# Value rows as the stationary tile with results turned back, and the order inside an attention step

## Chip, cores and metric

The kernel runs on one core of one Trainium2 chip. The metric is the device time of one execution in microseconds (us). The engines are named as the profile names them: PE (TensorE matmul), PEld (its weight load), DVE (VectorE), ACT (ScalarE), POOL (GpSimd) and SP (the queue that starts most transfers).

## What is computed

A two-layer encoder trunk runs over 768 token rows: a prompt of 512 and a sample of 256, which never see each other. Each layer adds three things to the residual: a token mixer, a cross attention on a memory, and a convolution feed-forward. The change touches the token mixer's two self-attentions (8 heads of 64 each) and the output product after them. Cut to that:

```python
def token_mixer(h, ...):
    qa, ka, va, qb, kb, vb = jnp.split(h @ w_in, cuts, axis=-1)
    oa, _ = banded_attention(rope(qa), rope(ka), va, WINDOW_A, S, sink)   # 8 query heads, 2 key/value heads
    oa = rms_norm(oa.reshape(n, S, D_A), g_oa)
    ob = dilated_mixture(rope(qb), rope(kb), vb)                          # 8 heads
    ob = rms_norm(ob.reshape(n, S, D_B), g_ob)
    return jnp.concatenate([oa, ob], axis=-1) @ w_out
# inside an attention, for one block of 128 queries and one head:
    p = jnp.exp(s - m[..., None])
    den = jnp.sum(p, axis=-1)
    o = jnp.einsum('nkgqs,nskd->nqkgd', p, v) / den
```

## The kernel before, in words

All products run in two-part arithmetic: each operand is split into a rounded high part and the low rest, both in a reduced 32-bit format, and a product is high x high + high x low + low x high, so three matmuls where one would stand.

The mixer's attention is cut into *units*: one tile of 128 queries (`t`, 0 to 5) and one head. There are three stages. Stage A is the banded attention, 48 units with two or three blocks of 128 keys (tiles 1 and 2 have three, tiles 0, 3, 4 and 5 two). B0 and B1 are the dilated attention, heads 0 to 3 and 4 to 7, 24 units each, with four key blocks for prompt tiles and two for sample tiles. That is 112 + 80 + 80 = 272 pairs of unit and key block in a layer.

A unit goes through these items: `score` (PE, queries x keys into one of two banks), `softmax` (DVE, one custom operation that masks and takes the maximum), `exp` (ACT), `t probs` (PE turns each 128x128 block of probabilities with an identity; ACT then casts the high part out of the bank, DVE subtracts for the low part), `value` (PE). Four units make a group. When the group's last `value` is done, `gather` (ACT copies, DVE adds the two halves) and `normalise` (DVE) write 256 columns of the residual buffer.

In `value` the turned probabilities are the stationary tile. For each key block there are two matmuls: the high probabilities against high and low value columns together (128 columns move), and the low probabilities against the high ones (64 columns move). The key lines are:

```python
mm(PS[:, bank, o:o + 2 * hd], PT[:, i % 2, 0, b * P:(b + 1) * P],
   rows.rearrange("p s c -> p (s c)"), b == 0, False)
ins = mm(PS[:, bank, o:o + hd], PT[:, i % 2, 1, b * P:(b + 1) * P],
         rows[:, 0, :], False, b == nb - 1)
```

The order of all work is one hand-written list, `plan_layer`, which every engine walks in order, doing the items that concern it and waiting on semaphores. `paired_items` makes the attention steps: step n holds the scores, softmax and exp of pair n, the turning of pair n-1's probabilities, and at its end the values of pair n-1. Between exp and values stands *side work* that keeps PE occupied: the input products of the next stage (`qkv`, six matmuls of 256 columns each) with `raw` and `prep` (ACT scales them out of the bank, DVE applies the rotary tables in four operations, and `t qk` turns the result) during A and B0, and the first half of the output product (`outa`) during B1.

After B1 the second half of the output product runs in pieces `out` of nine matmuls of 512 columns. Turnings of the memory (`t mem`), of the mixer's result (`t out`) and of the new residual (`t cross`) stand between the pieces. On DVE the same stretch has `rstd ob` (13 small operations for the root of the mean square), `scale mem` (a memory tile times its gain), `add` and `part`. Then the memory's value product (`memv`) begins, whose banks must first have been read by `add`.

PE is called through the helper `mm`, so every matmul has line 829 and every turning line 881.

## Time and profile before

| | us |
|---|---|
| median of 3 runs | 2220.79 |
| lowest, highest | 2220.66, 2221.88 |
| the profiled execution's own time | 2221.51 |
| its span, first to last instruction | 2219.7 |
| PE busy | 2156.4 |
| DVE busy | 1098.3 |
| POOL busy | 941.9 |
| ACT busy | 631.2 |

Matmuls are pipelined, and one matmul's recorded time is longer than the distance to the next, so what one costs is read from the starts of runs of them, not from its mean duration. Busy time of DVE and ACT can be read as it stands.

### The profile page before, as it was taken

What the parts mean: (1) busy time and instruction counts of PE and PEld (TensorE: products, weight loads), DVE (VectorE), ACT (ScalarE), POOL (GpSimd) and SP (SyncE); (2) the same over time, 40 slices, a digit from 0 to 9 for tenths busy, and PEclk for the clock granted to TensorE, in tenths of its full rate; (3) what the DMA queues carried; (4) which work ended last, traced back from release to release, by engine and by line L of the source; (5) the groups of instructions that cost most, each with busy time, mean ns of one, the idle gap of its engine ahead of it and who ended that gap; (6) DMA issues with size and microseconds to landing.
All of it is one profiled execution on the core that took longest, in us unless ns stands there. A gap on an engine that the chain in (4) does not pass through costs nothing. (4 is left out here: it accounts for less than half of the span.)

```text
span 2219.7 us, 36514 instructions
## 1 busy us (share of the span) xinstructions
PE 2156.4 (97%) x13528; PEld 2000.6 (90%) x13528; DVE 1098.3 (49%) x2170; ACT 631.2 (28%) x1562; POOL 941.9 (42%) x1090
## 2 busy tenths in 40 slices
PE   7999999999999999999999999999999999999997
PEld 7989888997999899899898998889989989998996
DVE  4575756336554155235355666553465432451453
ACT  3455464324311011001044554633442100110012
POOL 3312213542455455555442222236235555564554
PEclk9999999999999999999999999999999999999999
DMA  6201022221122112212241000222111212212222
GB/s 219 75 20 30 30 77 86 68 66 39 49 66 66 64 60 66 66 57 66 67 152 39 30 30 30 86 76 86 39 48 59 66 60 64 66 57 66 66 62 90
DMA packets 41892, 144.86 MB, mean 65 GB/s; under 512 B 4784, under 2 KB 5040, under 8 KB 41520
## 3 DMA queue, kind: packets, MB, share of 16 engines
q1 hardware_dynamic: 33792, 118.12, 16.9%
q10 hardware_dynamic: 7984, 25.11, 3.2%
q8 instruction: 83, 1.36, 0.3%
q14 instruction: 33, 0.27, 0.0%
HBM read 133.78 MB, written 9.44 MB: 65 GB/s over the span
## 5 line engine op out<-in xcount | busy, mean ns | idle before, releaser
L779 POOL CAST w_hi<-w_landed_tile 128x1024 fp32r<-128x1024 f32 x216 | 227.5, 1053 | 1241.2 <-PE ps L829 1229.7
L783 POOL TENSOR_TENSOR w_lo<-w_landed_tile,w_hi 128x256 fp32r<-128x256 f32 x864 | 706.6, 848 | 17.3
L829 PE MATMUL ps<-x_turned,w_hi 128*128 128x384 f32 x3072 | 659.4, 335 | 1.9 <-DVE regions L1532 1.9
L829 PE MATMUL ps<-w_hi,x_turned 128*128 128x256 f32 (+1 forms) x2304 | 547.3, 319 | 7.2 <-ACT scratch L1285 7.2
L829 PEld LDWEIGHTS ps<-x_turned,w_hi 128*128 128x128 f32 x3072 | 541.2, 188 | 3.4 <-issue 3.2
L829 PEld LDWEIGHTS ps<-w_hi,x_turned 128*128 128x128 f32 x2304 | 388.1, 191 | 30.0 <-ACT scratch L1285 4.9
L829 PE MATMUL ps<-x_turned,w_lo 128*128 128x384 f32 x1536 | 390.1, 334 | 0.0
L829 PE MATMUL ps<-w_hi,regions 128*128 128x512 f32 (+1 forms) x1312 | 375.0, 369 | 0.3 <-POOL w_lo L783 0.3
L829 PE MATMUL ps<-w_lo,x_turned 128*128 128x256 f32 (+1 forms) x1152 | 357.1, 310 | 0.0
L829 PEld LDWEIGHTS ps<-x_turned,w_lo 128*128 128x128 f32 x1536 | 277.5, 188 | 0.0
L829 PEld LDWEIGHTS ps<-w_hi,regions 128*128 128x128 f32 x1312 | 238.8, 188 | 42.4 <-POOL w_lo L783 0.7
L1335 ACT ACTIVATE scratch<-scratch 128x768 f32<-128x768 f32 x44 | 37.3, 848 | 827.1 <-DVE scratch L1602 827.1
L829 PE MATMUL ps<-w_lo,regions 128*128 128x512 f32 (+1 forms) x656 | 241.7, 368 | 0.0
L829 PEld LDWEIGHTS ps<-w_lo,x_turned 128*128 128x128 f32 x1152 | 220.6, 191 | 8.6
L1591 DVE TENSOR_TENSOR rows<-ps,rows 128x768 f32<-128x768 f32 x44 | 42.1, 957 | 303.2 <-PE ps L829 295.1
L1619 DVE TENSOR_TENSOR x_residual<-ps,x_residual 128x512 f32 (+1 forms) x72 | 48.8, 691 | 246.9 <-PE ps L829 246.9
L829 PEld LDWEIGHTS ps<-regions,probs_turned 128*128 128x128 f32 x1280 | 158.9, 191 | 7.9 <-DVE probs_turned L1441 1.9
L1251 ACT CAST probs_turned<-ps 128x256 fp32r<-128x256 f32 (+2 forms) x240 | 97.8, 449 | 238.6 <-PE ps L881 238.6
L829 PE MATMUL ps<-regions,probs_turned 128*128 128x128 f32 (+2 forms) x1280 | 158.8, 269 | 2.3 <-DVE probs_turned L1441 1.8
L1303 ACT ACTIVATE probs<-probs,minus_maxima 128x256 f32<-128x256 f32 (+2 forms) x240 | 139.1, 588 | 19.4 <-DVE minus_maxima L1497 18.4
L829 PEld LDWEIGHTS ps<-w_lo,regions 128*128 128x128 f32 x656 | 123.6, 188 | 20.4
L1436 DVE SCALAR_TENSOR_TENSOR x_turned<-ps,gain_columns_of_layer,x_turned 128x512 fp32r<-128x512 f32 (+1 forms) x128 | 74.0, 612 | 116.1 <-ACT x_turned L1247 116.1
(93 smaller groups left out, 2052.2 us busy)
## 6 DMA issues: line engine op xcount, KB each, us to landing
w_landed_tile<-weights_dram SPq DMA_DIRECT2D x216, 512.0 KB, 3.5
x_hbm<-x_residual ACTq DMA_DIRECT2D x2, 3072.0 KB, 13.9
x_residual<-x_hbm ACTq DMA_DIRECT2D x4, 1536.0 KB, 8.0
rows<-mem_in_dram ACTq DMA_DIRECT2D x8, 512.0 KB, 4.3
scratch<-mem_in_dram ACTq DMA_DIRECT2D x8, 512.0 KB, 5.0
x_residual<-x_in_dram SPq DMA_DIRECT2D x9, 256.0 KB, 8.5
gain<-gains_dram ACTq DMA_DIRECT2D x3, 512.0 KB, 15.3
out<-x_residual SPq DMA_DIRECT2D x3, 512.0 KB, 4.2
```

Of the source, the lines that this page charges most:

```text
L779: nc.gpsimd.tensor_copy(W_HI[:, s, :], W_IN[:, s, :]).then_inc(w_rounded, 1)
L783: ins = nc.gpsimd.tensor_tensor(W_LO[:, s, c], W_IN[:, s, c], W_HI[:, s, c].bitcast(F32), ALU.subtract)
L829: ins = pe.matmul(dst, lhsT, rhs, start=start, stop=stop, skip_group_check=True)
L1251: nc.scalar.copy(hi, src).then_inc(hi_done, 1)
L1303: nc.scalar.activation(p, p, ACT.Exp, bias=NB[:, col:col + 1], scale=-1.0, accum_out=DEN[:, col:col + 1]).then_inc(exp_done, 1)
L1335: nc.scalar.activation(gelu[b], gate[b], ACT.Gelu).then_inc(gelu_done, 1)
L1436: nc.vector.scalar_tensor_tensor(lo, src, gain_column(it), hi.bitcast(F32), ALU.mult, ALU.subtract).then_inc(lo_done, 1)
L1591: nc.vector.tensor_tensor(halves(gs), g, halves(RSROW), ALU.mult).then_inc(conv_step, 1)
L1619: nc.vector.tensor_tensor(x, PS[:, t, :], x, ALU.add).then_inc(down_added, 1)
```

## The change

Four things change. (1) `value` becomes `values`, done once for a group of four units: the value block (high and low columns side by side, 128 in all) is the stationary tile and the turned probabilities of two units move, 256 columns, first the high ones and then the low ones. The result lies with head columns on the partitions, so it is copied out of its bank by ACT (`take`), turned back by PE in four 128x128 blocks (`t heads`), and from there `gather`'s old copy and add put it into the residual buffer. To share a stationary tile, a group of B0 and B1 is now two heads by two tiles, no longer four heads of one tile. (2) In a step, `t probs` of the pair ahead now stands first, then the scores; on DVE the low parts thus come ahead of softmax. `values` still stands at the end of the step, in every second step; `t heads` falls in the middle of the next step's side work; `normalise` is one step later. (3) The probabilities have room for four units in high and low form. The low part lies in a buffer that shares its space with `rows` (for A and B0) or in a dead region (for B1). So the statistics' `rstd mem` moves from A to B1. The results to turn back lie in `rows`, or for B1 in `scratch`, so memory tile 2 is loaded, scaled and turned after B1, with tile 3. (4) In the output pieces `t mem`, `t out` and `t cross` therefore shift: `scale mem 2` now stands behind `rstd ob`, and the four `t cross` pairs one piece later, while `part` stays behind the same piece.

The core of the diff:

```diff
+    for t0, m, j, u in product(range(0, NT, 2), range(2), range(2), range(2)):
+        out.append((t0 + j, 2 * m + u) + stream(t0 + j))
...
+        step += [("t", "probs") + u for u in back]
         step += [("score",) + u for u in two]
         done = pairs[n - 2] if n > 1 else None
         full = None
         if done and (done[1] + 2) % GROUP[done[0]] == 0:
-            full = ("gather", done[0], done[1] // GROUP[done[0]])
+            full = (done[0], done[1] // GROUP[done[0]])
+            step.append(("take",) + full)
         step += [("softmax",) + u for u in two]
-        step += [("t", "probs") + u for u in back]
-        if full:
-            step += [full, ("normalise",) + full[1:]]
-        step += [("exp",) + u for u in two]
...
-        step += [("value",) + u for u in back]
+        exps = [("exp",) + u for u in two]
+        step += (exps[:1] + [("t", "heads") + full] + exps[1:]) if full else exps
...
+        if last:
+            step += normalised_items(last)
+        last = full
+        if back and back[1][1] % GROUP[back[1][0]] == GROUP[back[1][0]] - 1:
+            step.append(("values", back[1][0], back[1][1] // GROUP[back[1][0]]))
...
+def normalised_items(group):
+
+    stage, g = group
+    out = [("normalise", stage, g)]
+    if stage == "A" and g + 1 < len(units("A")) // GROUP["A"]:
+        out.append(("sink", "A", g + 1))
+    if stage == "B1" and g % 2:
+        out += [("square", "ob1", g - 1), ("square", "ob1", g)]
+    return out
+
+
+def beside(step, side):
+
+
+    at = [n for n, it in enumerate(step) if it[:2] == ("t", "heads")] or \
+        [n for n, it in enumerate(step) if it[0] in ("value", "values")] or [len(step)]
+    first = len(side)
+    if at[0] < len(step) and step[at[0]][0] == "t":
+        first = 2 if len(side) > 3 else 1
+    return step[:at[0]] + flat(side[:first]) + step[at[0]:] + flat(side[first:])
...
-    for step, (k, half) in zip(beside, product(range(KD // 2, KD), range(2))):
+    side = [last[1:] + [("memload", 2, TURNED), ("memload", 3, TURNED)], turn[2:3], turn_items("out", 6), turn[3:4]]
+    side += [turn_items("out", 7) + [("rstd", "ob"), ("unspill", 1)]]
+    side += [[("scale", "mem", 2), turn[4]], turn[5:6], []]
+    items += last[:1] + turn[:2]
+    for step, (k, half) in zip(side, product(range(KD // 2, KD), range(2))):
         items += [("out", 0, k, half)]
...
-    turn = [[]] + [turn_items("cross", k) for k in range(4)] + [[("part", t) for t in range(NT)]]
-    for step, (k, half) in zip(turn + [[]] * 2, product(range(KD // 2, KD), range(2))):
+    side = [[("scale", "mem", 3), turn[6]], turn[7:]] + [turn_items("cross", k) for k in range(4)]
+    side[5] = side[5] + [("part", t) for t in range(NT)]
+    for step, (k, half) in zip(side + [[]] * 2, product(range(KD // 2, KD), range(2))):
         items += [("out", 1, k, half)]
...
+                elif kind == "values":
+                    _, stage, g = it
+                    t, _, k0, k1 = units(stage)[4 * g]
+                    free(l, it, O_BANK)
...
+                    pe.wait_ge(lo_done, at(l, ("t", "probs", stage, 4 * g + 3)))
+                    nb = (k1 - k0) // P
+                    for v in range(2):
+                        head = v if stage == "A" else 2 * (g % 2) + v
+                        for b in range(nb):
+                            values = region(stage, "v")[:, k0 // P + b, head].rearrange("p s c -> p (s c)")
+                            for s in range(2):
+                                ins = mm(PS[:, O_BANK, v * 256:(v + 1) * 256], values, pt(stage, s)[:, v, b, :],
+                                         b == 0 and s == 0, b == nb - 1 and s == 1)
+                    ins.then_inc(heads_out, 1)
...
+                elif kind == "take":
+                    act.wait_ge(heads_out, at(l, it))
+                    nc.scalar.copy(heads(it[1]), PS[:, O_BANK, :]).then_inc(taken, 1)
+                elif kind == "t" and it[1] == "heads":
...
+                    nc.scalar.copy(attn_out(stage, g), attn_bank(stage, g)[0]).then_inc(hi_done, 1)
```

What this does to the order on the engines is shown at three places. The first is PE in B0, at the end of a four-key-block step. Before, a value matmul names the moving value rows (`regions`) first and the stationary probabilities second, and the two shapes alternate; scores (`regions` alone) follow, then the turning (`eye,probs`):

```order
L829 MATMUL ps<-regions,probs_turned 128x128
L829 MATMUL ps<-regions,probs_turned 128x64
L829 MATMUL ps<-regions 128x512 x6
L881 MATMUL ps<-eye,probs 128x128 x8
L829 MATMUL ps<-w_hi,x_turned 128x256
```

With the change the probabilities move, in 256 columns, against value rows, in every second step; the turning of probabilities now stands ahead of the scores, and `eye,rows` is the turning back of `t heads` inside the next step's side work:

```order
L889 MATMUL ps<-probs_turned,regions 128x256
L889 MATMUL ps<-probs_turned_low,regions 128x256
L943 MATMUL ps<-eye,probs 128x128 x8
L889 MATMUL ps<-regions 128x512 x6
L889 MATMUL ps<-w_hi,x_turned 128x256
L943 MATMUL ps<-eye,rows 128x128 x4
```

The alternating pair of value rows repeats 8 times in such a step before, and 8 times in every second step with the change; the turning has moved ahead of the scores, and four turnings are new in every second step.

The second place is DVE in stage A, two-key-block steps: `ISA probs,minus_maxima` is softmax, `probs_turned` the low part, `x_residual<-ps` the add of a gathered group. Before:

```order
L1497 ISA probs,minus_maxima<-ps,mask_a,sink 128x256
L1497 ISA minus_maxima 128x1
L1441 TENSOR_TENSOR probs_turned<-ps,probs_turned 128x256 x2
L1511 TENSOR_TENSOR x_residual<-ps,x_residual 128x2x2x64
L1519 TENSOR_TENSOR denominators<-denominators,sink_exp 128x4
L1520 RECIPROCAL reciprocals<-denominators 128x4
L1526 TENSOR_TENSOR x_residual<-x_residual,reciprocals 128x2x2x64
```

And with the change:

```order
L1528 TENSOR_TENSOR probs_turned_low<-ps,probs_turned 128x2x128 x2
L1584 ISA probs,minus_maxima<-ps,mask_a,sink 128x256
L1584 ISA minus_maxima 128x1
L1606 TENSOR_TENSOR denominators<-denominators,sink_exp 128x4
L1607 RECIPROCAL reciprocals<-denominators 128x4
L1615 TENSOR_TENSOR x_residual<-x_residual,reciprocals 128x2x2x64
```

The two low parts have moved ahead of softmax, and the add stands in the step before `normalise`.

The third place is DVE between the output pieces, after the last low part of `t out` (`x_turned`). `newton` and `rstd` are the end of `rstd ob`, `scratch<-scratch,rstd,gain` is `scale mem`, `regions` the low part of a `t mem`, `x_residual` the `add` of three tiles. Before:

```order
L1392 TENSOR_TENSOR newton<-newton,rstd 128x6
L1393 SCALAR_TENSOR_TENSOR rstd<-newton,rstd 128x6
L1441 TENSOR_TENSOR regions<-ps,regions 128x4x128 x3
L1428 SCALAR_TENSOR_TENSOR scratch<-scratch,rstd,gain 128x1024
L1441 TENSOR_TENSOR regions<-ps,regions 128x4x128
L1545 SCALAR_TENSOR_TENSOR x_residual<-ps,rstd,x_residual 128x512 x3
```

And with the change:

```order
L1475 TENSOR_TENSOR newton<-newton,rstd 128x6
L1476 SCALAR_TENSOR_TENSOR rstd<-newton,rstd 128x6
L1511 SCALAR_TENSOR_TENSOR scratch<-scratch,rstd,gain 128x1024
L1528 TENSOR_TENSOR regions<-ps,regions 128x4x128
L1634 SCALAR_TENSOR_TENSOR x_residual<-ps,rstd,x_residual 128x512 x3
```

Three low parts no longer stand between the root and the first `scale mem` of this stretch, and the first low part of `t mem` behind the root is now that of the tile that is scaled there.

## Rows read from the trace of the kernel before

**Rows 1.** The page's line of busy time and instructions by engine

```profile
PE 2156.4 (97%) x13528; PEld 2000.6 (90%) x13528; DVE 1098.3 (49%) x2170; ACT 631.2 (28%) x1562; POOL 941.9 (42%) x1090
```

**Rows 2.** Windows A, B0, B1, then layer two's A: length, engines busy, clock, DMA

```profile
89.00:200.00 111.00, 106.05 (x899) 98.12 (x898) 80.53 (x255) 60.09 (x196) 20.61 (x26) 1.00 0.10 30
200.00:283.00 83.00, 78.59 (x653) 73.26 (x654) 54.88 (x128) 40.35 (x106) 21.14 (x25) 1.00 0.08 26
283.00:366.00 83.00, 82.83 (x568) 71.88 (x567) 49.05 (x123) 48.23 (x133) 16.19 (x21) 1.00 0.20 64
1185.00:1296.00 111.00, 105.71 (x893) 97.89 (x894) 80.52 (x255) 60.31 (x197) 20.21 (x26) 1.00 0.10 30
```

**Rows 3.** Groups of PE by shape: the value matmuls (cross attention's included)

```profile
L829 PE MATMUL ps<-regions,probs_turned 128*128 128x128 f32 x640 | 143.9, 283 | 2.3 <-DVE probs_turned L1441 1.8 <-DVE x_residual L1511 0.5
L829 PE MATMUL ps<-regions,probs_turned 128*128 128x64 f32 x544 | 123.5, 245 | 0.0
```

**Rows 4.** Timeline, a B1 step of four key blocks: start, us, engine, what

```profile
319.30 1.87 PE L829 MATMUL ps<-regions,probs_turned 128*128 128x128 f32 x16
321.09 0.96 PE L829 MATMUL ps<-regions 64*128 64x512 f32 x6
321.99 1.09 PE L881 MATMUL ps<-eye,probs 128*128 128x128 f32 x8
...
322.68 1.07 ACT L1251 CAST probs_turned<-ps 128x512 fp32r<-128x512 f32 x2 [2.50 <-PE ps L881]
...
322.84 0.48 PE L829 MATMUL ps<-w_hi,x_turned 128*128 128x512 f32 x1
```

**Rows 5.** Timeline, PE in side work of stage A: matmuls that move 256 columns

```profile
102.41 0.28 PE L829 MATMUL ps<-w_lo,x_turned 128*128 128x256 f32 x1
102.53 0.40 PE L829 MATMUL ps<-w_hi,x_turned 128*128 128x256 f32 x2
102.77 0.28 PE L829 MATMUL ps<-w_lo,x_turned 128*128 128x256 f32 x1
```

**Rows 6.** Timeline, a stage A step of three key blocks

```profile
111.10 0.87 PE L881 MATMUL ps<-eye,probs 128*128 128x128 f32 x6
...
111.42 0.62 DVE L1497 CUSTOM_DVE_ANT_0 probs<-ps,mask_a,sink 128x384 f32<-128x384 f32 x1 [0.72 <-PE ps L829]
111.69 0.86 ACT L1251 CAST probs_turned<-ps 128x384 fp32r<-128x384 f32 x2 [2.79 <-PE ps L881]
...
112.50 1.01 DVE L1441 TENSOR_TENSOR probs_turned<-ps,probs_turned 128x384 fp32r<-128x384 f32 x2
...
113.31 0.62 ACT L1303 ACTIVATE probs<-probs,minus_maxima 128x384 f32<-128x384 f32 x1
...
113.81 0.21 ACT L1303 ACTIVATION_READ_ACCUMULATOR probs<-probs,minus_maxima 128x1 f32 x1
```

**Rows 7.** Timeline, output pieces around the root `rstd ob` and a `scale mem`

```profile
371.82 0.82 PE L881 MATMUL ps<-eye,x_residual 128*128 128x128 f32 x6
...
374.24 0.16 DVE L1404 TENSOR_TENSOR sums<-sums 128x6 f32<-128x6 f32 x1
...
374.54 0.60 PE L881 MATMUL ps<-eye,scratch 128*128 128x128 f32 x4
...
376.65 0.17 DVE L1393 SCALAR_TENSOR_TENSOR rstd<-newton,rstd 128x6 f32<-128x6 f32 x1
...
382.45 1.28 DVE L1428 SCALAR_TENSOR_TENSOR scratch<-scratch,rstd,gain 128x1024 f32<-128x1024 f32 x1 [0.94 <-DMA scratch<-mem_in_dram]
```

**Rows 8.** Timeline, the last `t cross` before `memv`, then `part`, `add`, `memv`

```profile
399.81 0.82 PE L881 MATMUL ps<-eye,x_residual 128*128 128x128 f32 x6
...
402.23 3.69 DVE L1556 TENSOR_TENSOR x_residual<-x_residual,rows 128x512 f32<-128x512 f32 x6
405.84 4.04 DVE L1545 SCALAR_TENSOR_TENSOR x_residual<-ps,rstd,x_residual 128x512 f32<-128x512 f32 x6
...
406.73 0.36 PE L829 MATMUL ps<-w_hi,regions 128*128 128x256 f32 x1
```

More of the change, by code:

```diff
@@ L105, in paired_items @@
     steps = []
+    last = None
     for n in range(len(pairs) + 2):
@@ L218, in beside_first_dilated @@
     out[-1] += third[len(third) // 5 * 5:] + [[("unspill", 0)]]
-    return [flat(step) for step in out]
+    return out
 def beside_second_dilated():
     dense = first_half_out()
-    out = [dense[i] + dense[i + 1] for i in range(0, len(dense), 2)]
-    out[2] = [("memload", b, TURNED) for b in range(3)] + out[2]
+    out = [dense[i:i + 2] for i in range(0, len(dense), 2)]
+    out[2].insert(0, [("memload", b, TURNED) for b in range(2)])
     turn = turn_items("out", KD // 2) + turn_items("out", KD // 2 + 1)
     for i, item in enumerate(turn):
-        out[3 + i].insert(1, item)
-    for b in range(3):
-        out[7 + b].append(("scale", "mem", b))
+        out[3 + 2 * i].insert(1, [item])
+    for part in range(4):
+        out[part].append([("rstd", "mem", part)])
+    for b in range(2):
+        out[7 + b].append([("scale", "mem", b)])
     for t in range(NT):
-        out[5 + t].append(("square", "ob0", t))
+        out[5 + t].append([("square", "ob0", t)])
     return out
@@ L271, in weave @@
     for i, step in enumerate(main):
-        before = [x for x in step if x[0] != "value"]
-        out += before
         want = (i + 1) * len(side) // len(main)
-        while done < want:
-            out += side[done]
-            done += 1
-        out += step[len(before):]
+        out += beside(step, side[done:want])
+        done = want
     return out
@@ L286, in beside_each @@
     for i, step in enumerate(steps):
-        before = [x for x in step if x[0] != "value"]
-        out += before + (sides[i] if i < len(sides) else []) + step[len(before):]
+        out += beside(step, sides[i] if i < len(sides) else [])
     return out
@@ L344, in plan_layer @@
     side += second[EARLY + 6:]
-    for part in range(4):
-        side[12 + 3 * part].append(("rstd", "mem", part))
     steps = paired_items(("A", "B0", "B1"))
@@ L351, in plan_layer @@
     items += beside_each(steps[a:b], beside_first_dilated(third[SOONER:], oa))
-    items += beside_each(steps[b:], beside_second_dilated())
+    items += beside_each(steps[b:-1], beside_second_dilated())
+    last = steps[-1]
     turn = [("t", "mem", b, half) for b in range(NM) for half in range(2)]
-    beside = [turn_items("out", 6), turn_items("out", 7) + [("rstd", "ob"), ("unspill", 1), ("memload", 3, TURNED)]]
-    beside += [[turn[2]], [turn[3]], [turn[4], ("scale", "mem", 3)], [turn[5]], [turn[6]], [turn[7]]]
-    items += turn[:2]
-    for step, (k, half) in zip(beside, product(range(KD // 2, KD), range(2))):
+    side = [last[1:] + [("memload", 2, TURNED), ("memload", 3, TURNED)], turn[2:3], turn_items("out", 6), turn[3:4]]
[3 more added lines that the diff above has]
+    for step, (k, half) in zip(side, product(range(KD // 2, KD), range(2))):
         items += [("out", 0, k, half)]
@@ L402, in out_bank @@
 def out_bank(stage, g):
-    if stage == "B1" and g % 2 == 0:
-        return 0
     return 2 if stage == "X" and g % 2 == 1 else O_BANK
@@ L421, in banks_of @@
         return [(S_BANK + it[2] % 2, ("softmax",) + it[1:])]
+    if kind == "values":
+        return [(O_BANK, ("take",) + it[1:])]
     if kind == "value":
@@ L685, in t_src @@
                 return [PR[:, it[3] % PR_SLOTS, i * P:(i + 1) * P] for i in range((k1 - k0) // P)]
+            if what == "heads":
+                return [heads(it[2])[:, v * 256 + n * P:v * 256 + (n + 1) * P] for n, v in product(range(2), range(2))]
             stage, c, p = it[2:]
@@ L874, in do @@
                         pe.wait_ge(normalised, at(l, ("normalise", "X", it[3] * NT + it[2])))
+                    elif what == "heads":
+                        pe.wait_ge(taken, at(l, ("take",) + it[2:]))
                     elif what == "probs":
@@ L1270, in do @@
                         act.wait_ge(lo_done, at(l, ("t", "qk", "B1", 1, 2)))
+                    elif use == TURNED and b == 2:
+                        act.wait_ge(turned, at(l, ("t", "heads", "B1", len(units("B1")) // GROUP["B1"] - 1)))
                     elif use == TURNED and b == 3:
@@ L1437, in do @@
                                                    ALU.mult, ALU.subtract).then_inc(lo_done, 1)
+                elif kind == "t" and it[1] == "heads":
+                    dve.wait_ge(hi_done, at(l, it))
+                    dst = attn_out(*it[2:])
+                    nc.vector.tensor_tensor(dst, attn_bank(*it[2:])[1], dst, ALU.add).then_inc(lo_done, 1)
                 elif kind == "t":
@@ L1514, in do @@
                     group = GROUP[stage]
-                    c = (g * group) % 16
+                    c = column(stage, g * group)
                     dve.wait_ge(exp_done, at(l, ("softmax", stage, (g + 1) * group - 1)))
```

99 lines of the change are left out of this document (60 added, 39 removed).

## The prediction

> **What bounds the kernel now.** I read the page's busy line first: PE is busy for 97% of the span and no other engine for half of it [rows 1]. That alone doesn't say that less PE work means less time, so I took the windows of the stages that the change touches. In A, PE is busy for 106.05 of 111 us, in B0 for 78.59 of 83, in B1 for 82.83 of 83, and the second layer's A repeats the first's within 0.4 us; TensorE's granted clock is 1.00, its 2.4 GHz level, in all of them [rows 2]. So PE idles for 5.0 + 4.4 + 0.2 = 9.6 us of a layer's attention, and otherwise time there goes as PE's instructions go. The next engine is DVE, and it is close in A: 80.53 of 111 us [rows 2]. Two questions follow: what does PE's new work cost, and do the new waits eat it?
>
> **Value matmuls.** The groups list 640 matmuls that move 128 columns and 544 that move 64; 96 of the 640 are cross attention's and stay [rows 3]. So A, B0 and B1 have 544 pairs over two layers (272 in a layer), 1088 matmuls. What one costs is read from starts: sixteen of them take 321.09 - 319.30 = 1.79 us, 0.112 each, although half move 64 columns and half 128 [rows 4]. Before: 1088 x 0.112 = 121.9 us.
>
> After, a group's pair of units shares a stationary tile, so there are half as many matmuls, 544, of 256 columns. The trace has this shape in the side work: three starts in 102.77 - 102.41 = 0.36 us, 0.120 each [rows 5]. After: 544 x 0.120 = 65.3 us. The columns that move grow by a third, but the matmul count is what these rows show to be paid for.
>
> The Trainium skill, page "TensorE: Matmul & The Clock Gate", section "Back-to-back issue gap", gives for an isolated matmul a gap of its columns over 2.4 GHz plus 2.5 ns, which makes an estimate of 29, 56 and 109 ns for 64, 128 and 256 columns. By that rule a pair costs 85 ns and its successor 109, and the change would lose; the trace's 112 ns for either small shape disagrees [rows 4], and the same section says itself that the formula under-counts small matmuls that load weights.
>
> **Turning back.** 24 groups in a layer, four blocks each, two layers: 192 new turnings. Eight take 322.84 - 321.99 = 0.85 us [rows 4], 0.106 each: 20.4 us. From both sides: they could be no cheaper than the starts show, and if a pair of bank waits opened around each group, some 0.2 us x 48 = 10 us would come on top; I put that into the waits below.
>
> PE's sum: -121.9 + 65.3 + 20.4 = **-36.2 us**. By stage and layer: a group with four key blocks goes from 32 x 0.112 to 16 x 0.120 + 0.42, saving 1.24; with three, 0.83; with two, 0.41. A has four groups of three and eight of two: 6.6 us. B0 and B1 have four of four and two of two each: 11.6 us together. Two thirds of the gain thus lie where PE has hardly any idle time to take it back.
>
> **The copies.** `take` is a new ACT copy of 512 columns from a bank; the nearest row is the cast of that size, 1.07 / 2 = 0.54 us [rows 4], 48 of them, 26 us of ACT. ACT has 51 us idle in A alone [rows 2], so its busy time isn't the matter; its place is. The copy, the add and normalise of a group stay as many as they were, so DVE's work doesn't change.
>
> **The order inside a step.** Before, softmax, exp and the low parts had a whole step to themselves: scores came first, and their probabilities were turned in the next step behind the next scores. Now a loop closes within one step: turn the pair ahead, cast, low parts, softmax, exp, turn. I walk it for three key blocks. From the turning's start the casts begin after 111.69 - 111.10 = 0.59 us, the first is done 0.43 later, the two low parts take 1.01, softmax of the first unit 0.62, and two exps of 0.62 with a closing read of 0.21 follow [rows 6]: 0.59 + 0.43 + 1.01 + 0.62 + 2 x 0.62 + 0.21 = 4.1 us. The next step's second turning, which needs the second exp, stands some 0.33 us into it (three turnings). So PE needs 3.8 us of work in such a step, 4.2 where the copy of `t heads` stands between the exps. Its work is 0.65 for turning, some 0.7 for scores (three quarters of the 0.90 in [rows 4]), two or three side items of 6 x 0.12 = 0.72, and on average 0.72 + 0.22 for values and turning back: 3.8 to 4.5 us. With two blocks I scale both by three quarters and less: a loop of about 3.1, work of about 3.3. With four the loop is at most 4.1 x 4/3 = 5.4, and the work in B0 is some 6 us (the stage's 78.6 busy us less 5.8 over 12 steps), so it's covered. In A it is a tie: the loop costs nothing where three side items stand in a step, 0.2 to 0.4 us where two do or where the copy stands between the exps, and more where rotary work or `raw` copies stand on DVE or ACT in the same step; PE's idle time in A came from those steps already. Bounds: the idle 5.0 us of A and 4.4 of B0 could vanish, since DVE has lost `rstd mem` there (-9.4 a layer), or each of A's 24 steps could wait another 0.4 (+10 a layer). I take +1.5 a layer, **+3 us**, nearer to the idle time that is there.
>
> **The output pieces.** Three waits are new. First, `t mem 2` needs `scale mem 2`, which now stands on DVE directly behind `rstd ob`. Counted from the turning of `t out 7` at 371.82, the root begins at 374.24 and ends at 376.82, and a scale takes 1.28: it's done at about 378.1. PE has one piece in between and wants the next turning at 374.54, as it does before [rows 7]. Before, the item there needed no scale. So PE waits 378.1 - 374.5 = 3.6 us a layer; behind it stand all further pieces. Second, `t mem 3` needs `scale mem 3`, behind three adds: by the same durations about 0.6 us. Third, the last `t cross` now stands one piece later, and DVE begins `part` only behind it. In the trace `t cross` starts at 399.81, `part` runs from 402.23, `add` from 405.84, and `memv` starts at 406.73, just as the first add is done [rows 8]. The pieces on PE between turning and `memv` shrink from three to two, a third of 406.73 - 399.81 = 6.9 less the turning, 2.1 us, while DVE's chain stays as long: PE waits 2.0 us. Together 6.2 a layer, **+12.4 us**. Bounds: nothing, if DVE reaches root and `part` that much earlier because its other work is done sooner, and 16 us. I take the walked value. The loads of memory tiles 2 and 3 now start behind B1's last squares, with five pieces of 2.1 us from there to the scale; I take them as hidden. A late one would show as DVE waiting on a transfer, as the scale in [rows 7] did for 0.94 us.
>
> **Sum.** 2221.5 (the profiled execution's own time, 0.7 above the median of the runs) - 36.2 + 3 + 12.4 = 2200.7. Against the median that is 2200; I say **2200 us**.
>
> **Rivals.** (a) *All of PE's saving arrives.* For it: DVE is nowhere full, and one wait often absorbs the next. Against it: the root is a chain of 13 operations directly ahead of the scale that PE needs. 2221 - 36 = 2185, with the waits of A shrinking too 2180. (b) *The loop in A becomes the bound.* Place: low parts ahead of softmax on DVE; every step waits for the second exp. For it: the tie above and DVE's 73% in A. Against it: most steps keep three side items. Each 0.1 us in 48 steps costs 4.8 us; 0.43 us in each (20.5 / 48) undoes the gain, and 0.8, which is two copies' worth, makes 2200 + 38 = 2238: slower. (c) *Columns, not matmuls, are paid for.* Stationary loads hide, and time goes as columns: 192 for a pair against 256, so the values would cost 121.9 x 256 / 192 = 162.5, and with the turnings and waits the kernel would be slower by 40.6 + 20.4 + 15.4 = 76: 2297. Against it: [rows 4] show no difference between 64 and 128 columns, and [rows 5] the very shape. (d) *Nothing gained.* The waits eat exactly the saving: a case of (b) at 0.4 a step, 2220. The page's isolated gap of the Trainium skill is a weaker form of (c): by it PE would gain no time and the kernel be some 24 + 15 us slower.
>
> **Chances.** Forecast, 2192 to 2209: 0.62. (a), 2179 to 2191: 0.19. (b) with (d), 2210 to 2240: 0.16, of which about 0.06 lie within 0.2% (4.4 us, about what a measurement can tell from no change), 0.05 below and 0.05 above. (c): 0.03. So faster 0.86, same 0.06, slower 0.08. The range 2184 to 2212 holds the forecast, more than half of (a) and the lower end of (b): 0.62 + 0.12 + 0.06 = 0.8.
>
> **What would show it.** In the trace of the changed kernel: starts of value matmuls 0.12 us apart and half as many; turnings back 0.11 apart; A about 105 us long, B0 about 77, B1 about 77. One wait of PE of some 3.6 us for a `scale mem` on line 1511 behind the root, once a layer, and one of some 2 us before `memv`. If A isn't shorter than 108 us, the loop (b) is at work. If the output pieces show no such waits, (a) is right. The prediction would be most wrong if a matmul that loads value rows and moves probabilities doesn't keep the pace of the same shape in the side work.

## The result, and the profile after

The changed kernel takes 2228.05 us (median of 6 runs, 2226.3 to 2231.86) where the kernel before takes 2220.99: a ratio of 1.0031 with an interval of [1.0021, 1.004]. It is slower by 7 us, and 28 us above the forecast. The profiled execution took 2227.17 us.

The windows of the three stages, cut in both kernels from a stage's first score to the next stage's (the last at B1's last score), answer to [rows 2], whose windows for B0 and B1 were cut beside the stages: B0 really runs from 198.97 to 288.13. Each row gives the window, its length, the busy time of PE, PEld, DVE, ACT and POOL (with the count of instructions), the granted clock, and DMA's share and GB/s. Before:

```profile
88.71:198.97 110.26, 105.31 (x892) 97.79 (x892) 80.53 (x255) 60.09 (x196) 20.90 (x27) 1.00 0.10 30
198.97:288.13 89.16, 84.75 (x704) 78.96 (x703) 58.66 (x139) 43.50 (x114) 21.42 (x25) 1.00 0.10 31
288.13:356.67 68.54, 68.37 (x465) 58.61 (x464) 39.60 (x97) 41.14 (x110) 12.34 (x15) 1.00 0.21 70
```

After:

```profile
87.24:196.62 109.38, 102.34 (x830) 90.71 (x830) 75.88 (x239) 67.75 (x207) 20.37 (x27) 1.00 0.10 30
196.62:283.48 86.86, 81.29 (x647) 73.15 (x647) 57.70 (x141) 48.03 (x122) 20.84 (x25) 1.00 0.10 32
283.48:349.99 66.51, 65.21 (x413) 52.76 (x412) 41.65 (x109) 44.07 (x116) 11.99 (x15) 1.00 0.19 64
```

The attention became shorter by 0.9 + 2.3 + 2.0 = 5.2 us; the forecast saving was 18 a layer. PE had 62 + 57 + 52 matmuls fewer and yet hardly finished earlier. The instructions themselves cost what was forecast or less, by the starts in the timeline that answer to [rows 4, 5] (start, length, engine, line, operation, and in brackets, where there are any, the engine's idle time just before and what ended it):

```profile
146.00 0.28 PE L889 MATMUL ps<-probs_turned,regions 128*128 128x256 f32 x1
146.13 0.28 PE L889 MATMUL ps<-probs_turned_low,regions 128*128 128x256 f32 x1
...
147.45 0.60 PE L943 MATMUL ps<-eye,probs 128*128 128x128 f32 x4
147.97 0.62 PE L889 MATMUL ps<-regions 64*128 64x256 f32 x6
...
149.34 0.60 PE L943 MATMUL ps<-eye,rows 128*128 128x128 f32 x4
149.70 0.36 PE L889 MATMUL ps<-w_hi,x_turned 128*128 128x256 f32 x1
```

Twelve value matmuls take 147.45 - 146.00 = 1.45 us, 0.121 each; four turnings back take 0.36, 0.090 each.

A part of the saving went into waiting. By the windows PE idled for 5.0 + 4.4 + 0.2 = 9.5 us of the layer's attention before and idles for 7.0 + 5.6 + 1.3 = 13.9 now. That is 4.4 of the 13 us that are missing in a layer. The other 8.5 stand in PE's busy time, which fell by 9.6 us and not by 18; a recorded matmul lasts 0.28 us where the next one starts 0.12 behind it, so a short stall doesn't show as idle time.

PE's turnings take two banks in turn, and a bank is free again when ACT has cast and DVE has subtracted. The waits of PE in the first layer's attention (reader, who released it, us in total, times, longest), before:

```profile
PE ps L881 <- DVE probs_turned L1441: 3.3, 6, 0.8
PE ps L881 <- DVE regions L1441: 2.5, 4, 0.9
```

And after:

```profile
PE ps L943 <- DVE regions L1528: 9.1, 12, 2.2
PE ps L943 <- ACT probs L1389: 2.0, 4, 0.8
```

L943 is PE's turning; `regions` on L1528 is the low part that DVE subtracts after a *rotary* turning (`t qk`). The step of units 26 and 27 shows one such wait, all of it in the timeline:

```profile
150.66 0.19 ACT L1389 ACTIVATION_READ_ACCUMULATOR probs<-probs,minus_maxima 128x1 f32 x1
150.72 0.68 DVE L1549 TENSOR_TENSOR scratch<-scratch,rope_tables 128x512 f32<-128x512 f32 x1
...
151.13 0.59 ACT L1335 CAST regions<-ps 128x512 fp32r<-128x512 f32 x1 [0.28 <-PE ps L943]
...
151.65 0.38 PE L943 MATMUL ps<-eye,probs 128*128 128x128 f32 x2
...
152.11 0.69 DVE L1557 TENSOR_TENSOR scratch<-scratch 128x512 f32<-128x512 f32 x1
152.72 0.68 DVE L1528 TENSOR_TENSOR regions<-ps,regions 128x512 fp32r<-128x512 f32 x1
...
153.46 0.44 PE L943 MATMUL ps<-eye,probs 128*128 128x128 f32 x2 [1.43 <-DVE regions L1528]
```

The second exp was done at 150.85, long before its turning could start. What the turning at 153.46 lacked was one of the two banks for turnings: a rotary result lay in it, its cast was done at 151.72, and its low part stood on DVE behind four rotary operations (150.72 to 152.80).

The output pieces show the three forecast waits, as [rows 7, 8] led to expect. The timeline:

```profile
371.96 0.47 PE L889 MATMUL ps<-w_hi,x_turned 128*128 128x512 f32 x1
...
373.89 0.39 PE L889 MATMUL ps<-w_hi,x_turned 128*128 128x512 f32 x1
...
376.41 1.28 DVE L1511 SCALAR_TENSOR_TENSOR scratch<-scratch,rstd,gain 128x1024 f32<-128x1024 f32 x1
...
377.85 0.63 PE L943 MATMUL ps<-eye,scratch 128*128 128x128 f32 x4 [3.57 <-DVE scratch L1511]
378.23 0.63 PE L889 MATMUL ps<-w_hi,x_turned 128*128 128x512 f32 x1
...
381.64 0.48 PE L889 MATMUL ps<-w_hi,x_turned 128*128 128x512 f32 x1
...
387.29 0.63 PE L943 MATMUL ps<-eye,scratch 128*128 128x128 f32 x4 [0.61 <-DVE scratch L1511]
...
407.49 0.35 PE L889 MATMUL ps<-w_hi,regions 128*128 128x256 f32 x1 [1.99 <-DVE x_residual L1634]
```

3.57 + 0.61 + 1.99 = 6.2 us. But the piece behind the first wait is slow too: from its first matmul to its ninth it takes 381.64 - 378.23 = 3.41 us, and the piece ahead of the wait took 373.89 - 371.96 = 1.93. Two windows (length, engines busy, granted clock) say why: no PE work in the first, and a clock near 0.5, the 1.2 GHz level, for most of the second (same columns as above).

```profile
374.28:377.85 3.57, 0.00 (x1) 0.04 (x1) 3.04 (x12) 0.00 (x0) 0.00 (x0) 1.00 1.01 328
378.80:382.10 3.30, 3.30 (x11) 2.54 (x10) 2.19 (x3) 0.30 (x1) 0.00 (x0) 0.54 0.35 139
```

The trace has four such stretches inside the execution, the kernel before none: this one, the same one in layer two, one behind that layer's wait ahead of `memv`, and one at the start of layer two.

### The profile page after: what moved, and what is told of

Read it like the earlier page. It is cut to its first block, busy times and chain, and to the rows that moved or that the text cites. A ratio compares the mean times of both kernels' runs of the same rounds, so it can differ in the third digit from the quotient of the medians.

```text
span 2225.4 us, 35908 instructions
## 1 busy us (share of the span) xinstructions
PE 2142.5 (96%) x13176; PEld 1967.1 (88%) x13176; DVE 1095.9 (49%) x2170; ACT 663.1 (30%) x1610; POOL 940.5 (42%) x1090
## 4 chain that ended last, share of the span: by engine, by line
PE 85%; DVE 8%; ACT 4%; issue 2%; DMA 0%; POOL 0%; ACTq 0%; POOLq 0%; DVEq 0%
PE ps L889 79%; PE ps L943 6%; DVE probs L1584 1%; ACT scratch L1371 1%; ACT probs L1389 1%; DVE probs_turned_low L1528 1%; DVE regions L1528 1%; DVE scratch L1549 1%; DVE scratch L1557 1%; DVE x_turned L1519 1%; ACT x_turned L1322 0%; DVE x_residual L1638 0%; ACT probs_turned L1335 0%; DVE scratch L1555 0%; DVE scratch L1552 0%
## 5 line engine op out<-in xcount | busy, mean ns | idle before, releaser
L889 PE MATMUL ps<-w_hi,x_turned 128*128 128x256 f32 (+1 forms) x2304 | 562.4, 323 | 6.2 <-ACT scratch L1371 6.0
L889 PE MATMUL ps<-regions 64*128 64x256 f32 (+3 forms) x800 | 120.0, 340 | 2.5 <-DVE regions L1528 1.8
L943 PE MATMUL ps<-eye,probs 128*128 128x128 f32 x640 | 101.2, 276 | 20.8 <-DVE regions L1528 15.7
```

The source lines that it names most:

```text
L889: ins = pe.matmul(dst, lhsT, rhs, start=start, stop=stop, skip_group_check=True)
L943: ins = pe.transpose(PS[:, t_bank(it), i * P:(i + 1) * P], s, EYE[:, :])
```

## The experiments

At first theory 1 was that the second exp is late (and, for the output pieces, that the three waits cost what they show); theory 2, from e5 on, is that a bank is late. The kernel before ran beside every group, between 2220.49 and 2221.54 us.

**e1, the output pieces put in another order.**

```diff
-    side = [last[1:] + [...], turn[2:3], turn_items("out", 6), turn[3:4]]
-    side += [turn_items("out", 7) + [("rstd", "ob"), ("unspill", 1)]]
-    side += [[("scale", "mem", 2), turn[4]], turn[5:6], []]
+    side = [last[1:] + [...], turn[2:3], turn_items("out", 6)]
+    side += [turn[3:4] + [("scale", "mem", 2)]]
+    side += [turn_items("out", 7) + [("rstd", "ob"), ("scale", "mem", 3), ("unspill", 1)]]
+    side += [turn[4:5], turn[5:6], turn[6:7]]
...
-    side = [[("scale", "mem", 3), turn[6]], turn[7:]] + [turn_items("cross", k) for k in range(4)]
-    side[5] = side[5] + [("part", t) for t in range(NT)]
+    side = [turn[7:]] + [turn_items("cross", k) for k in range(4)]
+    side += [[("part", t) for t in range(NT)]]
```

> The changed kernel with only the output pieces put in another order: memory tile 2 is scaled ahead of the root of the mixer's result and tile 3 right behind it, each with a piece of room before its turning, and the four turnings of the new residual stand one piece earlier again. Theory 1 (the three waits behind the root, behind the adds and ahead of memv cost what they show, 6.3 to 6.6 us a layer, and the stretches at 1.2 GHz that follow them go with them): 13 us of waits and 3 to 5 us of clock less, 2210 to 2214 us. Rival (DVE and ACT are late in these pieces whatever the order, so that the waits only move to the next item): 2222 us or more.

Measured 2210.8 us, 0.9956 [0.9939, 0.9972] of before: 17.2 us less than the changed kernel. In the window of the pieces the changed kernel has PE busy for 40.83 of 47 us at a clock of 0.96, and this one

```profile
365.00:412.00 47.00, 47.00 (x285) 40.92 (x285) 29.54 (x55) 12.16 (x23) 20.25 (x25) 1.00 0.35 113
```

Theory 1's part on the pieces stands: no wait of PE is left in that window. The waits were 2 x 6.2 = 12.4 us, and the three slow stretches behind them are gone too (the one at layer two's start stays, and one in its B0 is new).

**e2 to e4: the order inside a step.** e2 puts scores and softmax ahead of the turning again in the changed kernel; e3 moves the turning ahead in the kernel *before*; e4 is e1 and e2 together.

```diff
-        step += [("t", "probs") + u for u in back]
         step += [("score",) + u for u in two]
...
         step += [("softmax",) + u for u in two]
+        step += [("t", "probs") + u for u in back]
```

> The changed kernel with the order inside a step put back: scores, softmax, then the turning of the pair ahead; everything else (value rows stationary, results turned back, buffers, output pieces) stays. Theory 1 (the turning waits for the second exp because turning, cast, low parts, softmax and exp now close a loop within one step; that costs PE 10 to 13 us a layer): 2228 - 20 to 26, so 2202 to 2208 us, and the time from the first score of A to the last of B1 falls from 263 to 250 to 253 us a layer. Rival (the form itself costs it: the copies of take and the turnings back hold ACT, the banks and PE): 2224 to 2232 us, and that time stays at 261 us or more.

> The kernel before with one edit: in each step the turning of the pair ahead stands first and the scores follow. Its values, copies and output pieces are untouched. Theory 1 (this order closes the loop): PE waits at the second turning also here; the steps have 0.3 to 0.6 us more work of PE than in the changed kernel (values are dearer), so less is uncovered: 8 to 20 us slower than before, 2229 to 2241 us. Rival (the order alone costs nothing): 2219 to 2223 us.

> Both edits together: the output pieces as in the first run, the steps as in the second. Theory 1, with two separate losses that add: 2228 - 16 - 23 = 2189 us, between 2184 and 2196 us. Rival (the two losses share a cause, for instance DVE that is late at the end of B1 and carries that into the output pieces, so that one repair brings most of the other): 2198 to 2206 us.

Measured: e2 2221.95, only 6 us less and between its two ranges; e3 2244.53, 23 us slower than before and above both of its ranges; e4 2205.27, where 2189 was expected. e4's time lies in its rival's range, but not for the rival's reason: the gains of e1 and e2, 17.2 + 6.1 = 23.3 us, add up to e4's 22.8. So the order costs a lot where nothing else is changed, and yet putting it back brings little. e2's waits of PE in the attention:

```profile
PE ps L943 <- DVE probs_turned_low L1528: 7.2, 12, 1.9
PE ps L943 <- DVE regions L1528: 4.8, 6, 1.5
```

Nothing waits for an exp, and still 12 us are waits for banks: a third turning in the step (a group's turning back, or a rotary one) needs the bank of the first, whose low part on DVE now stands behind two softmaxes. Theory 1 fell here. In e3, which has only the order, the waits for the rotary low part grew from the 2.5 us above to

```profile
PE ps L881 <- DVE regions L1441: 6.9, 6, 1.6
```

Behind such waits e3's clock fell too. One stretch in its stage A (it has five inside the execution) reads

```profile
116.00:122.00 6.00, 6.00 (x29) 5.33 (x28) 5.08 (x14) 2.37 (x6) 0.00 (x0) 0.50 0.01 4
```

This is no small part of the 23 us: the mean granted clock is 0.992 in e3 and 0.998 before, which makes an estimate of up to 0.006 x 2242 = 13 us.

**e5 to e8: DVE's order, and the place of the turning back.** e5 (from the changed kernel) and e7 (from e4) reorder DVE alone, by a function that runs over DVE's copy of the list. e6 moves the turning back in e4; e8 is e6 and e7.

e5's rule for DVE's list, and then that of e7 and e8:

```diff
+        if it[0] == "softmax" and it[1] != "X":
+            while out[at - 1][0] in ("score", "take") or out[at - 1][:2] == ("t", "probs"):
+                at -= 1
...
+        if it[:2] == ("t", "probs") and it[2] != "X":
+            while out[at - 1][0] in ("softmax", "take", "score"):
+                at -= 1
```

In e6 and e8 the turning back stands behind both exps and all side items but one:

```diff
-        step += (exps[:1] + [("t", "heads") + full] + exps[1:]) if full else exps
+        step += exps + ([("t", "heads") + full] if full else [])
...
-        first = 2 if len(side) > 3 else 1
+        first = max(1, len(side) - 1)
```

> The changed kernel with one edit on DVE alone: in each step both softmax operations stand ahead of the two low parts; PE and ACT keep the order of the change (turning first). Theory 1 (the loop turning, cast, low parts, softmax, exp, turning sets the step): the loop is shorter by the two low parts, 0.7 to 1.4 us, so that PE's waits at the second turning go: 2228 - 10 to 20, so 2208 to 2218 us. Rival, theory 2 (each order on DVE makes one of its two customers late: with softmax first the two banks that turnings use come free later, so that the third turning of a step waits as it does in the second run): 2222 to 2230 us.

> The fourth run (both edits) with the turning back of a group moved from behind one or two side items to the last but one, behind both exps. Theory 2 (what is left in the scores-first order is a third turning in a step, which waits for one of two banks, whose low part stands on DVE behind both softmaxes; 6 us a layer ahead of turnings back): 2205 - 10 to 13 = 2192 to 2195 us. Rival (the time is set by the sum of DVE's and ACT's work in a step, so that the wait moves to the next step's turning): 2203 us or more.

> The fourth run with one edit on DVE alone: the two low parts stand ahead of the two softmax operations; PE keeps scores first, and the turning back stays where it was. Theory 2: banks come free 0.8 us or more earlier, the waits ahead of turnings back and of rotary turnings (12 us a layer) mostly go, while the exps, which then end some 1.5 us later, still have more than a step until their turning: 2186 to 2196 us. Rival (the exps become late instead, as in the changed kernel, since low parts stand ahead of softmax in both): 2205 to 2225 us.

> The edits of e6 and e7 together. Theory 2: either edit alone frees the turning back, so the second adds only the rotary turnings' share: 2184 to 2193 us. Rival (with low parts first, the second exp is late, and the heads at the end of a step hold ACT ahead of the next casts): 2200 us or more.

Measured: e5 2269.02, e6 **2193.49** (0.9871 [0.9854, 0.9887] of before), e7 2214.75, e8 2226.26. e6 came out as theory 2 said, and its waits for these banks come to half of e2's:

```profile
PE ps L944 <- DVE probs_turned_low L1529: 4.6, 7, 1.9
PE ps L944 <- DVE regions L1529: 1.8, 3, 1.4
```

But with DVE in the other order than PE, either way, the kernel is slower: e5 by 41 us than the changed kernel, e7 by 9.5 than e4, e8 by 33 than e6. e5 lies above both of its ranges. e7 and e8 lie in their rivals' ranges, but not for the late exps that these name: PE waits for exps for only 0.3 us of e7's first layer, and in e8's list of waits no exp stands. There it waits for banks again, 6.4 us for rotary low parts and 5.6 for results turned back. The timelines of the same step of stage A show it, first e6's:

```profile
128.31 0.80 PE L890 MATMUL ps<-regions 64*128 64x384 f32 x6
129.04 0.88 PE L944 MATMUL ps<-eye,probs 128*128 128x128 f32 x6
...
129.23 0.62 DVE L1585 CUSTOM_DVE_ANT_0 probs<-ps,mask_a,sink 128x384 f32<-128x384 f32 x1 [1.85 <-issue]
...
130.31 1.02 DVE L1529 TENSOR_TENSOR probs_turned_low<-ps,probs_turned 128x384 fp32r<-128x384 f32 x2
```

then e8's:

```profile
128.76 0.79 PE L902 MATMUL ps<-regions 64*128 64x384 f32 x6
129.48 0.87 PE L956 MATMUL ps<-eye,probs 128*128 128x128 f32 x6
...
130.58 1.02 DVE L1541 TENSOR_TENSOR probs_turned_low<-ps,probs_turned 128x384 fp32r<-128x384 f32 x2 [1.64 <-ACT probs_turned L1348]
131.51 0.61 DVE L1597 CUSTOM_DVE_ANT_0 probs<-ps,mask_a,sink 128x384 f32<-128x384 f32 x1
```

Counted from the first score, softmax begins after 0.92 us in e6 and after 2.75 in e8, where DVE stands idle for the cast of a turning that PE does behind the scores. The low parts gain little by it: they begin after 2.00 and 1.82.

The Trainium skill, page "PSUM — Partial Sum Buffer", section "Engine vs sequencer instructions", says that VectorE's queue is strictly first in, first out; e8's 1.64 us of idleness, with scores waiting behind it, agrees.

**e9 to e12: the corners.** e9 is e1 with e6's move of the turning back, and PE's turning still first. e10 is e6 with the sink's operations and B1's squares at the end of a step. e11 is e9 with e5's order on DVE, e12 the kernel before with e7's.

```diff
# e10
-        if last:
-            step += normalised_items(last)
+        tail = normalised_items(last) if last else []
+        step += tail[:1]
...
-        steps.append(step)
+        steps.append(step + tail[1:])
```

> The first run (output pieces repaired, turning of the pair ahead still first in a step, low parts still ahead of softmax) with the turning back of a group moved behind both exps and all side items but one, as in e6. If the order of turning and scores is a loss of its own (theory 1: the second exp is late, and where the turning back stands changes nothing about that): 2207 to 2214 us, as without the move. Rival (the place of the turning back, which kept the second exp waiting on ACT behind side work, is the whole loss): 2193 to 2200 us, as e6.

> The e6 kernel with the sink's two small operations, and the squares of B1's result, moved from ahead of a step's side work to the end of the step. In e6's step of units 42 and 43 ACT waits 1.67 us for DVE's subtraction for the sink, the rotary copy and the next casts stand behind it, and PE then waits 2.1 us, the longest wait left in A. Theory: in-order waiting on ACT carries that delay to PE, so 2 to 3 us a layer go, and the one stretch at 1.2 GHz with them: 2187 to 2190 us. Rival (the delay only moves on, into the next normalise that needs the sink): 2192 to 2195 us.

> The e9 kernel with both softmax operations ahead of the two low parts on DVE; PE still turns first and takes the scores behind. It fills the fourth corner beside e6 (scores first on PE, softmax first on DVE), e8 (scores first, low parts first) and e9 (turning first, low parts first). If DVE must serve in the order in which PE delivers (softmax behind scores, low parts behind turnings), crossing the two orders costs in both directions: softmax waits for scores while the casts for the low parts are ready, so banks come free late: 2240 to 2256 us. Rival (low parts ahead of softmax are the whole loss, whatever PE does): 2194 to 2205 us.

> The kernel before with one edit on DVE alone: low parts ahead of softmax, while PE keeps scores ahead of turnings. With the whole order of the change the kernel before took 2244.5 us. If the low parts ahead of softmax are what costs (they and their casts delay softmax and both exps, so that the second turning of the next step waits): 2232 to 2245 us. Rival (PE's order is what costs): 2219 to 2225 us.

Measured: e9 2231.94 and e12 2257.36, both above all of their ranges; e11 2247.14, in the range for crossed orders; e10 2193.22, in its rival's. With the pieces repaired and the turning back late, the four corners are

| us | softmax first on DVE | low parts first on DVE |
|---|---|---|
| scores first on PE | 2193.5 (e6) | 2226.3 (e8) |
| turning first on PE | 2247.1 (e11) | 2231.9 (e9) |

In each row DVE does better in PE's own order, by 33 and by 15 us. Agreeing is not all, though: e8, whose orders cross, is 6 us faster than e9, where they agree. And what PE's order is worth hangs on the place of the turning back: with it late, e6 and e9 differ by 38 us; with it early, e4 and e1 by 5.5. Without the changed values it is 2220.5 before, 2257.4 with the orders crossed (e12) and 2244.5 with both turned (e3); the fourth corner was not run. In e12 DVE waits in the first layer's attention

```profile
DVE probs_turned L1453 <- ACT probs_turned L1263: 81.1, 35, 6.1
```

where the kernel before has 1.8 us in 4 such waits; there DVE idles ahead of softmax instead (28.9 us for scores, 37.7 with no releaser that the profile shows), so not all of the 81.1 us is a loss.

In e9 a turning back at the end of a step stands right ahead of the next step's two turnings, which come first there, and takes a bank from them. `x_residual` on L1525 is the add that empties the bank of a turning back; e1 has no such wait:

```profile
PE ps L944 <- DVE x_residual L1525: 8.9, 11, 1.6
```

e10 gained nothing that can be told from e6: ACT's wait for the sink moved behind a cast and grew from 1.67 to 2.30 us.

**e13 to e15: which bank.** The rotary turning is swapped with the next piece's rotary operations that stood ahead of it, in the changed kernel, in e6 and in the kernel before.

```diff
+        if out[n][:2] == ("t", "qk") and out[n - 1][0] == "prep":
+            out[n - 1:n + 1] = [out[n], out[n - 1]]
```

> The changed kernel with one swap in the side work: the turning of a rotary result (with its cast and low part) stands ahead of the next piece's four rotary operations on DVE, no longer behind them. PE's order is the same. If the bank is what PE waits for (DVE frees it some 2 us earlier): most of the 18.2 us of waits for that low part go in two layers, 2210 to 2218 us. Rival (the second exp is what PE waits for; the swap changes nothing about it): 2225 to 2232 us. Second rival (DVE, which serves in order, now idles for the turning instead of working on the rotary operations, and all behind is later): 2232 us or more.

> The e6 kernel with the same swap. 3.7 us of its waits in two layers are put to that low part: 2189 to 2192 us by the bank, 2193 us or more by either rival.

> The kernel before with the same swap. Its waits for that low part are 5.4 us in two layers: 2215 to 2218 us by the bank, 2220 to 2224 us by the rivals.

Measured 2247.44, 2222.19 and 2245.72: 19, 29 and 25 us slower than without the swap. e13 and e14 came out as the second rival said; e15 lies above both of its ranges. e13's waits of PE, again in the first layer's attention:

```profile
PE ps L952 <- DVE regions L1537: 4.1, 6, 1.0
PE ps L952 <- DVE x_residual L1533: 2.7, 2, 1.8
PE ps L952 <- DVE probs_turned_low L1537: 2.3, 3, 1.0
PE ps L952 <- DVE scratch L1566: 2.1, 1, 2.1
PE ps L952 <- ACT probs L1398: 1.9, 4, 0.8
```

The wait for the rotary low part fell from 9.1 to 4.1 us and that for exps stayed (2.0, 1.9), so most of the former was a wait for the bank. Others took its place, since DVE now idles for each rotary cast.

These runs do not price the bank alone, because the swap also reaches the input products ahead of stage A, which the expectation had overlooked. There it made 5.4 us of new waits: A's first score comes at 92.92 us and no longer at 87.24, and layer two's A begins 6.0 us later behind the first layer's B1. That is some 11.5 of e13's 19 us. The attention itself is 4.5 us longer a layer, with two stretches at 1.2 GHz in it where the changed kernel has none.

## Why the prediction was wrong

**The step that failed is "the order inside a step", put at +3 us.** e1, which has the changed kernel's attention and no waits in the pieces, took 2210.8. From before's 2221.5 (in that group) less PE's 36.2 it should have taken 2185, so what this term stood for cost some 25 us, 13 a layer; the stated bounds were -9.4 to +10. e6 shows 17 of the 25 to be the order together with the place of the turning back, which the walk had only as a copy between two exps. Three things in the term were wrong.

- *The resource.* The walk followed turning, cast, low part, softmax, exp, turning, and left the two banks out. PE waited for banks (9.1 us of a layer) far more than for exps (2.0). The text did say that steps with rotary work would cost more, and dropped it because "PE's idle time in A came from those steps already". It did (2.5 us in 4 waits before), but the order made it more: 6.9 us in e3, which changes nothing else, and 9.1 here. That the scores between side work and turning had covered the rotary low part is how the timelines read; no run tests it by itself.
- *The place.* B0 was called covered, and B1 was not walked. Over half of what was missing is theirs: forecast 11.6 us, got 4.3; in A, forecast 6.6, got 0.9. The 6 us of work in a step of B0 were read from the window that was cut beside the stage; by the right one PE is busy for 84.75 us in 12 steps, some 6.6 in each behind the saving, so this misreading is not why B0 lost.
- *What is no wait.* Attention is 262.75 us long in the changed kernel, 253.63 in e6, where the windows of the three stages add up to

```profile
sum 253.63, PE 244.60 PEld 215.54 DVE 175.60 ACT 159.17 POOL 53.68; mean PE 81.53 PEld 71.85 DVE 58.53 ACT 53.06 POOL 17.89
```

PE idles for 13.9 us of the one and 9.0 of the other, so 4.9 of the 9.1 us between them are idle time and 4.2 are not. A part of these is the order by itself: from the last value matmul to the second side matmul behind scores and turnings, the step above takes 148.75 - 147.33 = 1.42 us, the same step of e6 148.37 - 147.00 = 1.37. The steps without a wait differ by the same 0.05 us throughout, 2.4 us in the 48 steps of a layer. Why a start costs more there stays open.

**Rival (b)** named the range in which it ended, 2210 to 2240, and the low parts ahead of softmax as its place; its sign came too, since A is 109.38 us long and so not shorter than 108. But its reason, a wait for the second exp in every step, isn't there: PE waits for exps 4 times in the layer, for 2.0 us. Nor is the low part ahead of softmax at fault by itself: behind turnings that come first on PE it is the better order (e9 against e11), behind scores that come first the worse (e8 against e6).

**Value matmuls** were right: 0.121 us each against 0.120 forecast, at half the count. One reading behind them was not: [rows 4] give only the mean of an alternating run. From start to start the trace has 0.143 us behind a matmul of 128 columns and 0.080 behind one of 64, together 0.223; the price of a pair, which the sum used, stands. **Turning back** was right as well: four take 0.36 us, and the side matmul behind follows after 0.20 (149.70 to 149.90) and not 0.12, so a group's costs 0.44, 0.110 each against 0.106. Rival (c) is out.

The isolated gap that the Trainium skill, page "TensorE: Matmul & The Clock Gate", section "Back-to-back issue gap", gives is out with it: the estimate was 85 ns for a pair and 109 for its successor, and the traces have 223 and 121. The prediction's last price for it, 24 + 15 us, is also worked out wrongly: 24 is in ns a pair, and with 544 pairs, turnings and waits it makes 13 + 20 + 15 = 49 us.

**The copies** went as said: ACT's busy time in A rose from 60.09 to 67.75 us, far from full.

**The output pieces** were right in mechanism and wait by wait (3.6, 0.6, 2.0 forecast; 3.57, 0.61, 1.99 measured). The term was short by the clock: 12.4 forecast, 17.2 undone by e1. The loads of the two memory tiles were hidden, as taken: DVE waits for no transfer in the pieces.

So the loss divides as 2221 - 36 + 25 + 17 = 2227, where 2228 was measured; this is no check, since 25 and 17 are differences of these same times. With both losses repaired, e6 reaches 2193.5, 8 us short of what PE's saving alone would give. Waits for banks remain (6.4 us of its first layer's attention by the rows above), and neither e10 nor e14 removed them. But they are not what is short: PE idles for 9.0 us of the layer's attention in e6 and for 9.5 before. Where these 8 us go stays open.

## What to carry to other kernels

An engine that serves in order mostly wants its list in the order in which its inputs arrive: before moving an item on one engine, write down for the next engine what arrives first, since an engine that is busy for 70% of a stage can still be the one that everybody waits for. Count the buffers that such a chain passes through, here two banks for three turnings in a step, and ask who empties each and what stands ahead of that. Set PE's idle time before and after beside what is missing: here it explained a third, and a new order of shapes had a price without any wait. A wait that would be 3 us by the walk may cost more by the clock behind it.

## What was not expected of the hardware

TensorE's granted clock fell to its 1.2 GHz level for a few microseconds behind some of PE's idle stretches. Three more windows of the changed kernel, the first at layer two's start, the others in its pieces:

```profile
1137.00:1140.00 3.00, 3.00 (x18) 3.00 (x17) 2.96 (x4) 0.07 (x1) 2.92 (x4) 0.57 0.89 246
1478.20:1481.00 2.80, 2.80 (x8) 2.19 (x7) 1.77 (x3) 0.42 (x1) 0.00 (x0) 0.52 0.37 151
1508.90:1511.90 3.00, 3.00 (x17) 3.00 (x17) 1.08 (x2) 0.00 (x0) 2.37 (x4) 0.55 0.00 0
```

It fell behind 3.57 us without work in both layers' pieces, and behind 1.99 us ahead of layer two's `memv`, but not behind the same 1.99 us in layer one. At layer two's start PE had waited for 1.76 us; the kernel before has a wait of 1.8 us there and kept its clock. Such a stretch cost some 1.5 us (3.41 against 1.93 for a piece to its ninth matmul). The Trainium skill, page "TensorE: Matmul & The Clock Gate", section "What's actually happening", says that the slow level is the default and that activity releases it. The trace agrees: 0.54 behind 3.57 us without work, and 1.00 again from 382.30 to 385.70, with PE busy all the while. The changed kernel's six runs spread over 5.6 us and before's over 1.2; that such stretches, more of them in one run than in another, make the spread fits their mean clocks (0.992 in the longest run, 0.995 in the profiled one), but was not tested.
